# Splitting the first eviction of R between VectorE and ScalarE in a hybrid DeltaNet layer

## The edit

The first R of the lane d = 0 is evicted by VectorE, which does it between filler X1 and the last part of A. ACT evicts that of d = 1 only. TensorE's product of level 1 waits for VectorE's signal for the one and for ACT's for the other.

```diff
+        r_dve = sig("first_r_by_dve")
...
             def merge_m(h, lv):
                 for d in range(2):
-                    q.wait_ge(*r_act.at((h, d, lv - 1)))
+                    q.wait_ge(*(r_dve.at(h) if (d, lv) == (0, 1) else r_act.at((h, d, lv - 1))))
...
             def first_r(h):
-                for d in range(2):
-                    q.wait_ge(*m_mm.at((h, d, 0)))
-                    e.activation(out=flat(Rm[:, 8 * d:8 * d + 8, :]), in_=bank(2 + d).bitcast(BF16), func=AF.Identity).then_inc(*r_act.up((h, d, 0)))
+                q.wait_ge(*m_mm.at((h, 1, 0)))
+                e.activation(out=flat(Rm[:, 8:16, :]), in_=bank(3).bitcast(BF16), func=AF.Identity).then_inc(*r_act.up((h, 1, 0)))
...
                         fill(h, "X1")
+                        q.wait_ge(*m_mm.at((h, 0, 0)))
+                        e.tensor_copy(out=flat(Rm[:, 0:8, :]), in_=bank(2).bitcast(BF16)).then_inc(*r_dve.up(h))
                         y_and_a(h, g, "a")
```

## The program it belongs to

```python
tmat = lower + jnp.eye(CHUNK, dtype=jnp.float32)
rhs = jnp.concatenate([v * beta[..., None], kb * jnp.exp(gc)[..., None]], axis=-1)
sol = lax.linalg.triangular_solve(tmat, rhs, left_side=True, lower=True, unit_diagonal=True)
u = sol[..., :dv]
w = sol[..., dv:]
```

## Baseline

| | before |
|---|---|
| time, median of 3 runs (lowest to highest) | 1102.26 us (1100.27 to 1104.25) |
| profiled execution: time | 1104.57 us |
| profiled execution: span of the slowest core | 1103.0 us |
| spans of the 8 cores | 1088.7 to 1103.0 us |
| TensorE busy | 982.1 us (89%) |
| VectorE (DVE) busy | 583.3 us (53%) |
| ScalarE (ACT) busy | 516.7 us (47%) |
| first_r's evictions, ACT L1105 | 16, median 1015 ns, from 487.7 to 798.4 us |
| chain that ended last | PE 70%, DVE 10%, ACT 8%, issue 7% |

### Its profile

How to read it: one execution, slowest core, us unless ns; L and a number is a source line. 1 busy time by engine, 2 the same in 40 slices (tenths; PEclk the granted TensorE clock), 3 DMA queues, 4 the chain that set the end, 5 groups by cost and what they waited for, 6 DMA issues and landing times.

```text
span 1103.0 us, 23769 instructions; the slowest of 8 cores (1088.7 to 1103.0 us)
## 1 busy us (share of the span) xinstructions
PE 982.1 (89%) x8677; PEld 602.6 (55%) x8750; DVE 583.3 (53%) x1154; ACT 516.7 (47%) x923; POOL 155.0 (14%) x289
## 2 busy tenths in 40 slices
PE   1399999999999899788898898998987899999997
PEld 0265555554654555456666566566664555566546
DVE  4354221211223878856888878888884555222114
ACT  3263111111334889666777777777772126111112
POOL 1200010000001000024233241332320000100000
PEclk9999999999999999869999999999999999999999
DMA  8992989742114620052360642624509756996003
GB/s 156 173 206 34 166 138 161 124 86 39 73 44 79 100 55 1 3 84 40 71 106 17 105 68 56 108 41 80 93 14 157 148 131 107 163 171 114 1 1 115
DMA packets 29408, 100.03 MB, mean 91 GB/s; under 512 B 5680, under 2 KB 13456, under 8 KB 21616
## 3 DMA queue, kind: packets, MB, share of 16 engines
q0 software_dynamic: 15664, 83.04, 44.4%
q1 hardware_dynamic: 13632, 15.47, 4.4%
HBM read 168.56 MB, written 9.44 MB: 161 GB/s over the span
## 4 chain that ended last, share of the span: by engine, by line
PE 70%; DVE 10%; ACT 8%; issue 7%; DMA 3%; DVEq 0%; ACTq 0%; SPq 0%; POOLq 0%
PE ps L437 28%; PE ps L458 14%; PE ps L625 8%; DVE t_scra L1392 2%; PE ps L416 2%; PE ps L692 2%; PE ps L839 2%; DMA t_ring<-w_gu 2%; PE ps L702 2%; PE ps L410 1%; DVE t_scra L1382 1%; PE ps L514 1%; PE ps L885 1%; PE ps L662 1%; DVE t_xT L1499 1%
## 5 line engine op out<-in xcount | busy, mean ns | idle before, releaser
L437 PE MATMUL ps<-t_uF,t_ring 128*128 128x512 bf16 (+1 forms) x1381 | 232.0, 327 | 6.9 <-DMA t_ring<-w_gu 5.0
L437 PEld LDWEIGHTS ps<-t_uF,t_ring 128*128 128x128 bf16 x1408 | 137.9, 98 | 99.9 <-issue 9.2
L1280 DVE TENSOR_TENSOR t_arena<-t_scrb,ps 128x512 bf16<-128x512 bf16 (+1 forms) x110 | 63.5, 580 | 230.0 <-PE ps L437 216.8
L947 ACT ACTIVATE t_scrb<-ps 128x512 bf16<-128x512 f32 (+1 forms) x110 | 56.0, 511 | 218.9 <-PE ps L437 218.8
L625 PE MATMUL ps<-t_uF,t_ring 128*128 128x384 bf16 x736 | 138.3, 332 | 3.8 <-DVE t_scra L1392 1.6
L458 PE MATMUL ps<-t_arena 128*128 128x512 bf16 (+1 forms) x672 | 119.5, 334 | 0.5
L1248 DVE SCALAR_TENSOR_TENSOR t_xT<-ps,t_modx,t_xT 128x512 f32<-128x512 f32 (+1 forms) x56 | 35.6, 636 | 131.0 <-PE ps L458 120.7
L1114 ACT ACTIVATE t_xT<-ps 128x384 bf16<-128x384 f32 (+2 forms) x264 | 96.8, 479 | 17.0 <-PE ps L710 13.6
L458 PEld LDWEIGHTS ps<-t_arena 128*128 128x128 bf16 x682 | 66.7, 98 | 50.2
L902 ACT ACTIVATE t_uF<-t_xT 128x512 bf16<-128x512 f32 (+1 forms) x64 | 32.2, 519 | 131.7 <-DVE t_xT L1248 122.5
L625 PEld LDWEIGHTS ps<-t_uF,t_ring 128*128 128x128 bf16 x736 | 67.7, 99 | 47.9 <-issue 11.5
(11 more groups left out here) (238 smaller groups left out, 1525.8 us busy)
## 6 DMA issues: line engine op xcount, KB each, us to landing
t_ring<-w_gu POOLq DMA_DIRECT2D x22, 1024.0 KB, 13.2
t_ring<-w_ada POOLq DMA_DIRECT2D x18, 1024.0 KB, 14.2
t_arena<-w_down POOLq DMA_DIRECT2D x13, 704.0 KB, 17.0
t_ring<-w_cxab POOLq DMA_DIRECT2D x8, 1024.0 KB, 18.3
t_ring<-w_qkv POOLq DMA_DIRECT2D x6, 1024.0 KB, 9.7
t_ring<-w_zg POOLq DMA_DIRECT2D x8, 512.0 KB, 6.9
x_s<-t_xT SPq DMA_DIRECT2D x8, 384.0 KB, 2.3
t_xT<-x_s SPq DMA_DIRECT2D x8, 384.0 KB, 14.2
```

Of the source, the lines that this page charges most:

```text
L437: i = e.matmul(ps[:, m * 512:m * 512 + WIDE[seg]], lhsT=r[:, o:o + 128], rhs=u_of(c, seg), start=(c == 0), stop=(c == 7))
L947: e.activation(out=scrb[ft % 2][:, SPAN[seg]], in_=gu_pair(l, n)[:, 0:WIDE[seg]], func=AF.Silu).then_inc(*sg.up((l, ft, seg)))
L1280: e.tensor_tensor(out=hTs[l][:, ft, SPAN[seg]], in0=scrb[ft % 2][:, SPAN[seg]], in1=gu_pair(l, n)[:, 512:512 + WIDE[seg]], op=ALU.mult).th ...
```

## Timing with the edit

Change in run time: +0.52%.

| | before | after |
|---|---|---|
| time, median | 1103.63 us | 1108.92 us |
| ratio, with 95% interval | | 1.0052 (1.0034 to 1.0071) |
| spans of the 8 cores, profiled execution | 1088.7 to 1103.0 us | 1095.4 to 1107.3 us |
| heads 2 to 7, median of the cores | 265.85 us | 269.20 us |
| scan product of level 2, heads 2 to 8 (below) | 7.25 us | 7.63 us |

What follows compares the result with a forecast made beforehand. The prediction took TensorE to pace the eight heads; 0.9 us less waiting for evictions and 1 us more for products held up by the state update summed to no change: 1102.4 us, range 1098.5 to 1107.

Steps and rivals of the forecast that it cites:

- What is removed: First merge level: TensorE's first merge product no longer waits for two evictions of R, at most 0.9 us less.
- The size of VectorE's delay ahead of the masks: Level 1: VectorE's copy, estimated at 0.77 us, puts the masks near 579.0 us in place of 578.11.
- that VectorE's gaps take up the rest: After the masks: VectorE's gaps absorb its lateness, except 0.1 to 0.2 us per head at the state update, 1 us in all.
- The danger named for the slower side: End of each head: VectorE's 0.9 us lateness reaches the eviction of U, 7 us in eight heads, 1109.5 us; slower 0.20.

Runs made afterwards that it cites:

- the later multiplication: Changed kernel with one of the two multiplications of `decays` moved from the front of level 1 to the end of level 2: 1.0011 of before.

## Looking back

### Why the prediction was wrong

The prediction said 1102.4 us and no change. The kernel took 1108.92 us, 1.0052 of before (1.0034 to 1.0071).

**The main cause: VectorE came 1.1 us late into a stretch that had 0.60 us to spare, and TensorE's scan product waited for it.** VectorE, asked to copy the first lane's R ahead of the last part of A (`y_and_a` in the diff), first stood still for 0.40 us until the transposes were done and then copied for 0.69 us. Everything behind it in its queue came 1.1 us later, and up to the state update of the scan, in the second of the six merge levels, it had two gaps that took up 0.60 us. The update started 0.48 us late. TensorE's scan product, which reads the updated state, started 0.38 us late (7.63 in place of 7.25 us from the transposes), in heads 2 to 7 on all eight cores and in the eighth on five. Six heads grew from 265.85 to 269.20 us. A wait and a copy of the same length given to VectorE with nothing else changed put that product at the same 7.63 us, made up 2.63 of these 3.35 us and cost 1.0025 (1.001 to 1.004). In the changed kernel, taking 0.5 us of other work out of the same stretch put the product back at 7.21 us and the time at 1.0011 (1.0002 to 1.0021); the same work taken out of the kernel before changed nothing (0.9998). Moving the copy behind the last part of A put the product back at 7.21 us and the time at 0.9998 (0.9983 to 1.0014).

**What is removed (at most 0.9 us): right in the smallness, and not collected.** The forecast took from the path what TensorE's first merge product waits for the two evictions. The product that waited for the two evictions is the first head's alone. There the change put another wait in its place, for the last part of A, which the copy had pushed back: four cores have 0.2 us of such a wait and the other four 0.8. In heads 2 to 7 the first merge product starts 2.47 us behind the transposes with and without the change.

**The size of VectorE's delay ahead of the masks: right.** The copy was estimated at 0.77 us and took 0.69; it was to begin 0.58 us after the transposes' start and began at 0.71; the masks of level 1, which VectorE puts on TensorE's first merge product, were to be 0.9 us late and were 0.79 late. That they still end in time for TensorE's next merge product held too: it starts at 5.07 us from the transposes before and at 5.03 after (medians).

**The step that failed: that VectorE's gaps take up the rest, with 0.1 to 0.2 us per head left at the state update.** That term measured 0.48 us at the state update and 0.38 us at TensorE's product behind it; a head grew by 0.44 us with the wait and the copy alone (2.63 us in six heads) and by 0.56 us with the whole change (3.35 us in six). The forecast went by VectorE's 17.8 us of idle time before the masks, which is a sum over all levels and heads. In the stretch that counts, from the copy to the state update, the timeline of the kernel before marks two gaps, of 0.22 and 0.21 us. Each takes up 0.30 us, as VectorE's rows overlap by 0.08 us where nothing holds them, and 1.09 less 0.60 leaves 0.49. The state update was named in the forecast, but the gaps ahead of it were not counted.

**What the forecast did not look at: whether a later wait takes the delay up.** None does: in the seventh head, on a core of each kernel, TensorE is 0.38 to 0.39 us late from level 3 to the end of the head. TensorE's wait of 1.38 us in level 3 looks like room, but it ends when ACT has evicted R, ACT does that behind a filler's eviction, and TensorE issues that filler (a projection that is to cover the waits of a merge) behind the late scan product. All three moved together, and in the third head the wait is 1.38 us before and after.

**The danger named for the slower side**, with 1109.5 us, came close to the measured time by chance: it had all of VectorE's lateness reach the eviction of U (the first half of the solution, at the end of a head) in eight heads. TensorE's wait there went from 2.7 to 2.4 us.

**What stays open.** Six heads lost 3.35 us and the last of the seven an estimated 0.4 to 0.5 (its scan product is 0.38 us late), together 3.8 of the 5.3 us between the medians. VectorE's part alone gave 2.63 of the 3.35 us; the other 0.7 us came with the split. About half of that is a standstill of VectorE that the change moved. On all eight cores of the kernel before, VectorE halts for 0.40 us in the eighth head, behind a wait that has already been met, ahead of L1538 in the scan, where it has room. In the changed kernel it halts as long on all eight cores, but earlier in its program, ahead of the first RT (L1487), and TensorE's wait for the transposes of the eighth head is 1.45 us in place of 1.10. With the wait and the copy alone that wait is 1.12 us. The rest, some 0.4 us, is not explained.

On three of the eight cores of the profiled execution, the two slowest among them, TensorE also ran a stretch of 3.4 us in the eighth head at a granted clock of 0.50, that is 1.2 GHz, where no core of the kernel before did. Eight products of a filler took 2.45 us there in place of 1.46, and the scan product of that head started at 8.77 to 8.86 us in place of 7.63. On the slowest core that adds an estimated 1.2 us to the 3.8. Just before, TensorE had stood for the 1.45 us just named. The same is seen on three cores of the kernel with the copy behind A, where that wait is 1.45 us too and the time is that of before, and on no core of the four kernels where the wait is 1.12 us or less. Whether the wait brings the lower clock about was not tested.

### What to carry to other kernels

An engine's idle total says little about where it can take work: count its gaps, with the overlap of its rows, only from the place of the new instruction to the first result that the bottleneck engine waits for. In a queue that works in order, a new instruction costs its wait as well as its length, and the wait is what can be avoided: put it behind work that is ready and that covers the wait (here one line further down, 1.005 becomes 1.000). And an idle stretch of the bottleneck engine is no reserve if what ends it hangs on work that the same engine issues after the delay.

### What the runs showed of the hardware

VectorE evicted 128x1024 bf16 columns of PSUM in 0.69 us, where ACT takes 1.02 us for the same; and it took the same 0.69 us for 128x512 float32 columns. The Trainium skill (VectorE: DVE Perf Modes, "The TRN2 errata") gives 120 + FD/Accel cycles at 0.96 GHz for such a copy. With an Accel of 2 for bf16 and 1 for float32 that is an estimated 0.66 us in both cases; the traces agree within 0.03 us. For ScalarE it gives 172 + FD/Accel cycles at 1.2 GHz, with an Accel of 1 an estimated 1.00 us, and the trace has 1.02.

In order means that a wait at the head of a queue holds back work that has nothing to do with it: the last part of A was ready and stood 0.40 us behind the copy's wait. The Trainium skill (PSUM — Partial Sum Buffer, "Engine vs sequencer instructions") states that the queues of ScalarE, VectorE and GpSimdE are strict FIFO; the trace agrees, with A at 577.34 us behind the copy at 576.73, and at 573.62 us ahead of it, 0.24 us after the transposes' start, where the two change places.

VectorE's standstills have places of their own. Counted along VectorE's records in the trace, the one of the eighth head is ahead of the 1852nd in the kernel before, in the changed one, and in those with the later multiplication and with the copy behind A, on all eight cores, whatever instruction stands there. All six traces have such halts of 0.40 us ahead of the 316th and the 444th record too, and 1852 less 444 is 11 times 128. What makes them is not shown.
